# One GpSimd weight subtraction of 128x2048 issued as two of 128x1024

## The edit

GpSimd's loop over its blocks no longer calls the helper `lo_half`, and issues two instructions for the two halves of the columns. It waits once for the upper part, ahead of the first, and counts the block as done once, at the second. VectorE goes on using its own whole subtractions.

```diff
             for n in BY_POOL:
-                lo_half(pool, n, lo_ready_pool)
+                pool.wait_ge(hi_ready, n)
+                for cols in (slice(0, CHUNK // 2), slice(CHUNK // 2, CHUNK)):
+                    ins = pool.tensor_tensor(lo(n)[:, cols], raw(n)[:, cols], hi(n)[:, cols].bitcast(F32), ALU.subtract)
+                ins.then_inc(lo_ready_pool, 1)
```

## The computation

```python
h = rms_norm(x, norm_mix_g)
q_a, k_a, v_a, q_m, k_m, v_m, o_m, i_m, f_m, g_a, g_m = split(h @ w_in)
y_attn  = moba_attention(rope(q_a), rope(k_a), v_a) @ w_branch_attn
y_mlstm = (rms_norm(mlstm(silu(conv(q_m, k_m)), v_m, i_m, f_m)) * sigmoid(o_m)) @ w_branch_mlstm
x = x + (sigmoid(g_a) * y_attn + sigmoid(g_m) * y_mlstm) @ w_out
gate, up = split(causal_dwconv(rms_norm(x, norm_ffn_g) @ w_up))
x = x + (silu(gate) * up) @ w_down
return rms_norm(x, norm_final_g)
```

## Baseline

| what | value |
|---|---|
| median of 3 runs | 338.87 us (338.04 to 340.52) |
| the profiled execution: its own time | 334.99 us |
| its span on the slowest core (core 4) | 333.2 us |
| busy share PE, DVE, ACT, POOL | 85%, 73%, 59%, 56% |
| POOL subtractions (L530) | 32, mean 5585 ns |
| DVE subtractions (L530) | 30, mean 3205 ns |
| HBM traffic | 72 MB, 216 GB/s over the span |
| 207 to 284 us, DMA share | 0.95 to 1.00 |

### One profiled run, no edit

The page is one execution under the profiler, slowest core; times in us unless marked ns, Lnnn a source line. Parts: engine busy times, 40 slices in busy tenths (PEclk is TensorE's granted clock), DMA queues, the critical chain, the costliest instruction groups (busy, mean ns, idle before and its releaser), DMA issues.

```text
span 333.2 us, 4616 instructions; the slowest of 8 cores (325.7 to 333.2 us)
## 1 busy us (share of the span) xinstructions
PE 284.4 (85%) x1337; PEld 197.8 (59%) x1337; DVE 243.2 (73%) x368; ACT 197.9 (59%) x278; POOL 188.3 (56%) x51
## 2 busy tenths in 40 slices
PE   4899899359999399999999999994999899939860
PEld 4677777257688278686555756552565555528640
DVE  0867588889879772276634437777999999999884
ACT  1562972655454580255777556765987776758523
POOL 1000084361199028040654538794999999999923
PEclk9999999959999979999999999999899999969997
DMA  6999630590723300694999969999899999960001
GB/s 137 341 334 323 226 125 2 191 311 3 284 95 126 126 2 1 214 353 153 354 321 340 338 193 294 337 338 341 288 320 316 320 347 318 313 234 1 0 0 31
DMA packets 11446, 72.40 MB, mean 217 GB/s; under 512 B 1557, under 2 KB 1685, under 8 KB 3231
## 3 DMA queue, kind: packets, MB, share of 16 engines
q1 hardware_dynamic: 10991, 72.01, 64.9%
q10 hardware_dynamic: 432, 0.11, 0.3%
HBM read 71.59 MB, written 0.26 MB: 216 GB/s over the span
## 4 chain that ended last, share of the span: by engine, by line
PE 33%; DVE 27%; issue 16%; ACT 12%; DMA 7%; SPq 2%; POOLq 1%; DVEq 0%; ACTq 0%; POOL 0%
DVE w_lo L530 11%; DMA x_own<-x_own 7%; DVE cv L1235 5%; PE ps L1324 5%; PE ps L1325 5%; PE ps L1329 5%; ACT w_hi L635 5%; PE ps L1294 4%; PE ps L1295 4%; PE ps L1296 4%; DVE rows L984 2%; ACT cv L818 2%; DVE rows L958 2%; DVE nrm L1213 1%; ACT xt L658 1%
## 5 line engine op out<-in xcount | busy, mean ns | idle before, releaser
L530 POOL TENSOR_TENSOR w_lo<-w_slot,w_hi 128x2048 fp32r<-128x2048 f32 x32 | 177.9, 5585 | 92.3 <-ACT w_hi L635 92.3
L635 ACT ACTIVATE w_hi<-w_slot 128x2048 fp32r<-128x2048 f32 x62 | 116.5, 1916 | 17.1 <-PE ps L1296 7.9
L530 DVE TENSOR_TENSOR w_lo<-w_slot,w_hi 128x2048 fp32r<-128x2048 f32 x30 | 96.0, 3205 | 9.1 <-ACT w_hi L635 7.2
L1324 PE MATMUL ps<-w_hi,h_hi 128*66 128x512 f32 x136 | 55.1, 405 | 4.1 <-POOL w_lo L530 4.1
L1325 PE MATMUL ps<-w_lo,h_hi 128*66 128x512 f32 x136 | 54.3, 399 | 0.0
L1329 PE MATMUL ps<-w_hi,h_lo 128*66 128x512 f32 x136 | 37.1, 394 | 0.0
L1324 PEld LDWEIGHTS ps<-w_hi,h_hi 128*66 128x66 f32 x136 | 18.9, 139 | 16.6 <-issue 5.8
L1294 PE MATMUL ps<-hT_hi,w_hi 128*128 128x512 f32 x64 | 26.2, 410 | 1.3 <-ACT vm L681 1.3
L1329 PEld LDWEIGHTS ps<-w_hi,h_lo 128*66 128x66 f32 x136 | 18.5, 137 | 12.7 <-issue 0.2
L1325 PEld LDWEIGHTS ps<-w_lo,h_hi 128*66 128x66 f32 x136 | 19.0, 140 | 11.6 <-issue 0.6
L1295 PE MATMUL ps<-hT_lo,w_hi 128*128 128x512 f32 x64 | 25.8, 403 | 0.0
(11 more groups left out here) (271 smaller groups left out, 468.2 us busy)
## 6 DMA issues: line engine op xcount, KB each, us to landing
w_slot<-w SPq DMA_DIRECT2D x62, 1024.0 KB, 8.7
xt<-x_tok SPq DMA_DIRECT2D x1, 2048.0 KB, 21.4
x_win<-xT SPq DMA_DIRECT2D x4, 256.0 KB, 6.7
w_slot<-w SPq DMA_DIRECT2D x4, 256.0 KB, 7.0
x_win<-xT SPq DMA_DIRECT2D x1, 1024.0 KB, 11.1
wif<-w_if SPq DMA_DIRECT2D x1, 272.0 KB, 11.4
x_own<-x_own SPq DMA_DIRECT2D x1, 264.0 KB
x<-x_own SPq DMA_DIRECT2D x1, 264.0 KB
```

The source lines that it names most:

```text
L530: eng.tensor_tensor(lo(n), raw(n), hi(n).bitcast(F32), ALU.subtract).then_inc(done, 1)
L635: act.activation(hi(n), raw(n), ACT.Copy).then_inc(hi_ready, 1)
L1324: pe.matmul(dst, hi(k), wh[:, k, :], start=first and k == 0, stop=False)
```

## Timing with the edit

Change in run time: +1.4%.

The change made the kernel slower: 342.61 us median (341.72 to 343.33, 4 runs) against 339.69 us for the kernel before beside it (338.04 to 345.82, 4 runs). The ratio is 1.0135, interval 1.0072 to 1.0198: a loss of 2.4 to 6.7 us. The medians are of all runs, the ratio is of the fast ones alone. The profiled execution took 341.72 us, its slowest core spans 340.0 us.

A forecast was written before the change was run, and what follows sets the result against it. It took GpSimd, never idle in the last third, to be slowed by turns with VectorE whose sum halves leave unchanged, the gain lying earlier. -5.0 - 2.2 + 1.3 + 1.0 = -4.9 us gave 334.0 us, range 330.5 to 338.5.

The forecast's parts named there:

- the gate rows: Early row chain TensorE waits for: short VectorE instructions behind a GpSimd subtraction wait less with halves, counted as -5.0 us.
- the norm step: Tiny VectorE instruction L1213 before the first up-projection's row scaling: half its 4.55 us behind GpSimd returns, -2.2 us.
- the late stretch: Last third, GpSimd never idle: no gain, 1.3 us for thirteen more instruction starts, perhaps 1 us for the last half.

## Review

### Why the prediction was wrong

I forecast 334.0 us, a gain of 4.9 us, as -5.0 at the gate rows, -2.2 at the norm step and +2.3 in the late stretch. The time rose by 1.35% (0.7 to 2.0%).

**The main cause of the loss** is the order of turns in the last third, where GpSimd subtracts 13 blocks without a pause and VectorE subtracts others beside it. There one engine waits for the other's whole instruction. With GpSimd's blocks in halves, VectorE's subtractions of later blocks got their turns ahead of halves that TensorE needed earlier: on every core 15 of them ended inside the stretch instead of 13, and it grew from 84.7 to 91.1 us on the median core. Of these 6.4 us the two turns are 4.4, and the second instructions of the 13 blocks 2.0. With all blocks split and VectorE's last two subtractions made to wait for GpSimd's last, it took 86.9 us with 13 turns, and the kernel was back at the time of before (ratio 1.0008, 0.996 to 1.0056). With only the 13 late blocks split, the kernel lost 1.11% (0.66 to 1.57%); with only the 19 early ones split it lost nothing (0.9952).

**The late stretch, counted as +2.3 us.** I had taken it that only the order of turns changes and not their sum, so that the stretch pays 1.3 us for 13 more instructions, at 0.1 us each, and perhaps 1 us for the last half. The order of turns was the right thing to name, and its price was wrong. The 0.1 us came from no row; the second instruction costs 0.15 us (a block with no VectorE subtraction beside it went from 4.61 to 4.76 us), so 2.0 us in all. And it wasn't one half behind one turn that cost 1 us: two VectorE turns of 2.2 us each went from behind GpSimd's end to before it. Together 6.4 us, of which 1.1 come back after GpSimd's end. I counted 2.3 and should have counted 5.3. The stretch was known to be saturated; in such a stretch the order is what sets when the needed block is ready, and I looked at the sum.

**The gate rows, counted as -5.0 us.** I had taken it that a short VectorE instruction behind a GpSimd block waits half as long, and that this brings 5 us. This is the step that failed outright. The held instruction did wait about 2.2 us less (5.10 to 2.88 us). But GpSimd's second half then took its turn, and the next short instruction, of 0.47 us by itself, waited for it and took 2.45. Two short instructions in a row pay for the two halves what one paid for the whole. I also took GpSimd's start on its second block as fixed, so that the last scan over the rows would get ahead of it. It isn't fixed: GpSimd waits for an upper part that ScalarE writes behind its own work on the gate rows, so its start moved with the rows and stayed 0.23 to 0.25 us ahead of the scan on all cores, before as after. The scan and its successor were held in the same way (3.17 and 2.09 us). The chain of gate rows went from 22.0 to 21.2 us (medians): 0.8 us instead of 5. None of TensorE's clock, which falls while TensorE waits for the rows, came back either: from 60 to 85 us its mean granted clock (1.00 is 2.4 GHz, the upper of its two levels, the lower being 1.2 GHz) was 0.80 on all cores before, and after the change 0.80 on seven and 0.73 on one. With only the first 19 blocks split and GpSimd's second halves of the first two held back until the rows were through, the chain took 18.0 us and the kernel was 1.85% faster than before (1.2 to 2.5%), so the path to the end was open, and only the turn was missing.

**The norm step, counted as -2.2 us.** This is a VectorE instruction on a tile of 66x1 ahead of the up-projections. It did give back 2.2 us where it stands: 4.55 to 2.35 us. How much of that reaches the end was not tried by itself. There GpSimd's next half costs nothing, as VectorE's next instruction on the path reads and writes a tile of the same size in 0.15 us without being held.

With the sizes measured, the sum is -0.8 - 2.2 + 5.3 = +2.3 us, just below the measured loss of 2.4 to 6.7. One term is missing from it, and the forecast had none for it: a VectorE product of 128x264 between the gate rows and the late stretch. It took over 9 us on one core of eight before and on seven after. In the seven kernels profiled here (before, the change and five variants of it), the way from the end of the gate rows to the start of the late stretch is 164.4 us on the 35 cores where it took over 9 us and 158.4 us on the 21 others (medians). What this adds to the time of the slowest core is not shown: in each of these seven profiles, that of before included, the slowest core is one where the product took over 9 us. The two parts run by themselves add up to +0.6% (-0.48 and +1.11), also less than the whole; what the rest is, if it is more than the spread of the runs, stays open.

The Trainium skill, "SBUF — State Buffer", section "SBUF: two separate sides", says that the port pair shared by VectorE and GpSimd is an exclusive lock, held for the whole instruction, and not a split of bandwidth. The trace agrees: in the kernel before, a VectorE subtraction takes 2.28 us by itself and 3.5 us beside GpSimd, and the extra 1.2 us are about what was left of GpSimd's block when it started (257.65 us; that block ends at 259.01 us).

### What to carry to other kernels

Where two engines take turns for whole instructions, cutting one engine's instruction into two helps the other only if it has a single short instruction waiting; a chain of short ones pays at each half. See first whether the long engine's start hangs on the same chain: then it moves along, and the chain doesn't get ahead of it. To let a chain through, the long engine has to wait between its halves until the chain is done. In a saturated stretch look at the order in which the consumer needs the pieces: smaller pieces let the other engine's later work in ahead, and one wait at the right place puts the order back.

### What the runs showed of the hardware

A turn is not always given at the next end of an instruction. One VectorE product of 128x264 (L1113 before, L1116 after) falls into a run of GpSimd blocks without a pause. In the kernel before it took 4.4 to 4.7 us on seven cores and 9.25 us on core 4; with halves, 9.2 to 9.8 us on seven cores and 2.7 us on one. Core 4 after, VectorE's and GpSimd's timeline:

```profile
100.98 9.22 DVE L1116 SCALAR_TENSOR_TENSOR qmT<-qth,qcv 128x264 f32<-128x264 f32 x1 [0.63 <-ACT qth L767]
```
```profile
100.42 2.41 POOL L611 TENSOR_TENSOR w_lo<-w_slot,w_hi 128x1024 fp32r<-128x1024 f32 x1
102.79 2.40 POOL L611 TENSOR_TENSOR w_lo<-w_slot,w_hi 128x1024 fp32r<-128x1024 f32 x1
105.16 2.39 POOL L611 TENSOR_TENSOR w_lo<-w_slot,w_hi 128x1024 fp32r<-128x1024 f32 x1
107.52 2.38 POOL L611 TENSOR_TENSOR w_lo<-w_slot,w_hi 128x1024 fp32r<-128x1024 f32 x1
```

The product waits from 100.98 us on, is passed over at 102.8, 105.2 and 107.5 us, and is through only when GpSimd has no next instruction. In the late stretch VectorE's subtractions are let in at the next end. Why this one is passed over, and on some cores only, was not tried. With the last 13 blocks split, and whole blocks here as in the kernel before, it took over 9 us on five of eight cores, so the whole blocks have both cases too. Over the seven kernels profiled it took over 9 us on 25 of 32 cores where these blocks are halves and on 10 of 24 where they are whole; that the halves make it more frequent is not shown beyond these counts. Where it happens TensorE waits 4 to 6 us for the keys behind it, otherwise about 1 us, and its mean granted clock from 105 to 130 us is 0.80 to 0.93, otherwise 1.00. This is much of the difference between the cores of one run.
